# First keys and values with x's row tiles outermost, own_t scaled inside head 0, and part of head 1's keys ahead of the first scores

## The chip, the cores and the metric

The kernel runs on the eight cores of one Trainium2 chip. Each core holds one block of 128 tokens of the sequence as its own and computes the keys and values of all 1024 positions for itself; no core waits for another. The metric is the device time of the slowest core in microseconds (us). TensorE (PE in the profile) multiplies, VectorE (DVE), ScalarE (ACT) and GpSimd (POOL) work elementwise, and SyncE (SP) issues almost all loads.

## The reference, cut to what matters

One layer of an encoder: a mixer of pooling and differential attention, a cross-attention and an MLP, all in float32. The change touches only the front of the mixer:

```python
xn = rmsnorm(h, norm_mix_g[l])
proj = xn @ w_in[l]
q = proj[..., 1024:2048].reshape(B, S, 8, 2, 64)
k = proj[..., 2048:3072].reshape(B, S, 8, 2, 64)
v = proj[..., 3072:].reshape(B, S, 8, 128)
...
s = einsum('bqhmd,bkhmd->bhmqk', q, k) * scale + bias      # two maps per head
p = softmax(where(allowed, s, -1e30))
a = p[:, :, 0] - lam * p[:, :, 1]
out = einsum('bhqk,bkhe->bqhe', a, v)
...
gates = sigmoid(xn @ w_gate[l] + b_gate[l])
```

The pooling branch needs the normed rows of the core's own tokens and of the 16 before them; the kernel holds these as `own_t`.

## The kernel before, in words

**Precision.** Every float32 matrix is split in two: a high part in TensorE's fp32r type (`w_hi`, `x_t_hi`) and the rest (`w_lo`, `x_t_lo`). A product is three matmuls: high by high, and the two mixed ones (`product`, L860 to L862). Weights are handled in units of 128 x 1024 elements (512 KB). For each unit SP loads `w_raw`, POOL or ACT copies it to `w_hi`, DVE subtracts to get `w_lo` (L1622), and TensorE waits for the semaphore `w_lo`. The units of the front are, in order: 0 the keys of head 0; 1 and 2 the values of heads 0 and 1; 3 to 6 and 7 to 10 the two halves of q; 11 the keys of head 1; 12 and 13 the gates' part 0; 14 the keys of head 2; 15 and 16 the gates' part 1; 17 and 18 the values of heads 2 and 3.

**x.** The transposed x (`x_t`, 1024 channels by 1024 positions) has eight row tiles of 128 channels and is loaded in two halves of 512 positions, four loads of 512 KB each (two row tiles by 512 columns). ACT makes `x_t_hi` with the gain (L1270) and squares x (L1277), DVE makes `x_t_lo` (L1679). The projections use x without its RMS factor; the factor is found beside them (squares summed on DVE, then over partitions on TensorE: `sum_squares`, L1010; then DVE and ACT: `x_norm`; then spread along a row by TensorE: `rstd_rows`, L1017) and put on keys, values, q and `own_t` later.

**TensorE's order in the front.** Keys of head 0 for the first half of the positions (all eight row tiles, then the bank is done), values job 0 (two tiles of positions, all eight row tiles), the relative-bias rows, values job 1, the sum of squares of half 0, keys of half 1, `rstd_rows(0)`, values job 2, sum of squares of half 1, q half 0, `rstd_rows(1)`, values job 3, `q_heads(0)`, q half 1, and then the heads. In each head h: scores of map 0, a part of the keys of head h+1, scores of map 1, two more parts of these keys, the transposes of the probabilities, the last part, `attend(h)`, gate part h.

**What sets the order elsewhere.** `_schedule` lists TensorE's steps and gives each its PSUM bank; `split_for(step, ahead=n)` on DVE splits the units that the step needs and, by default, two more, and does it where DVE's own code comes to that step. So moving a step on TensorE moves splits on DVE. POOL's high parts and SP's loads run in the order of the units, with the bias tile of the next head between them: SP loads the bias tile of head 1 when `bias_scores(0, 1)` is done, then the gates' bias (1 MB), then units 15, 16, and so on. All queues are in order.

`bias_scores(h, m)` (DVE, L1759) takes the scores of map m out of PSUM. Both maps use the same pair of banks, so `scores(h, 1)` waits for `bias_scores(h, 0)`, and `scores(h + 1, 0)` for `bias_scores(h, 1)`.

## Time and profile before

| | |
|---|---|
| time of 3 runs, us | 518.15, 518.46, 519.92 (median 518.46) |
| the profiled execution | 518.95 us; span of its slowest core, number 6: 517.1 us |
| spans of the eight cores | 512.7 to 517.1 us; cores 0, 2, 4, 6: 515.9, 516.7, 515.5, 517.1; cores 1, 3, 5, 7: 513.3, 512.7, 513.8, 513.3 |
| busy on core 6 | PE 486.4 us (94%), DVE 367.8 (71%), ACT 283.8 (55%), POOL 86.6 (17%) |
| granted TensorE clock on core 6 | 0.995 of full speed as a mean |
| from memory | 103.75 MB read, 2.66 MB written |

The table is read as follows. TensorE is busy nearly all of the span, so the time is the moment it starts, plus its work, plus the stops in between, plus a tail after its last matmul. The two groups of cores differ in when they start.

The page cuts the span into 40 slices of 12.9 us each; a digit is a busy share in tenths:

```
PE   0799999999999999999999889999999999999994
DVE  0788996784267535672069879989886589987992
DMA  7995517451165513384059699999989799999961
```

The first slice has no matmul at all; the stretch that the change touches is the first seven or eight slices, where DVE is nearly as full as TensorE.

### The profile page before, as it was taken

The numbers are of one execution on the slowest core, as the hardware profiler recorded it, in microseconds if no ns is written. First come the engines' busy times: TensorE is split into PE (matmuls) and PEld (weight loads), VectorE is DVE, ScalarE is ACT, GpSimd is POOL, SyncE is SP. The second block draws the span as 40 slices with busy tenths as digits, with TensorE's granted clock in tenths as the row PEclk, the third lists the DMA queues.
The fourth block names the chain that finished last, engine by engine and source line by source line (L and its number), as shares of the span: only waits on it lengthen the run. The fifth ranks groups of instructions, "written<-read, shape, count | busy, mean of one in ns | idle before, by whom it ended". The sixth has DMA issues, their size and how long they took to land.

```text
span 517.1 us, 7270 instructions; the slowest of 8 cores (512.7 to 517.1 us)
## 1 busy us (share of the span) xinstructions
PE 486.4 (94%) x2810; PEld 421.5 (82%) x2810; DVE 367.8 (71%) x465; ACT 283.8 (55%) x424; POOL 86.6 (17%) x64
## 2 busy tenths in 40 slices
PE   0799999999999999999999889999999999999994
PEld 0588878799888998889989888788888868888883
DVE  0788996784267535672069879989886589987992
ACT  1773344341333114652155879657777479998681
POOL 0204332243140602440123100000100001000110
PEclk9999999999999999999999999999999999999998
DMA  7995517451165513384059699999989799999961
GB/s 166 273 253 174 158 35 208 120 159 42 44 202 133 194 41 84 122 230 137 1 157 315 179 315 326 294 332 315 313 281 310 213 324 308 310 313 300 319 228 41
DMA packets 65347, 106.87 MB, mean 207 GB/s; under 512 B 3321, under 2 KB 25210, under 8 KB 65058
## 3 DMA queue, kind: packets, MB, share of 16 engines
q1 hardware_dynamic: 63874, 103.98, 66.7%
q10 hardware_dynamic: 1440, 2.45, 1.3%
q8 instruction: 22, 0.36, 0.3%
q14 instruction: 11, 0.09, 0.0%
HBM read 103.75 MB, written 2.66 MB: 206 GB/s over the span
## 4 chain that ended last, share of the span: by engine, by line
PE 64%; DVE 19%; issue 6%; ACT 4%; DMA 2%; SPq 2%; POOL 2%; POOLq 0%; DVEq 0%; ACTq 0%
PE bank L860 18%; PE bank L862 18%; PE bank L861 18%; DVE w_lo L1622 11%; PE transpose_banks L885 3%; DMA w_raw<-in_w_in 2%; SPq L713 2%; PE bank L946 1%; PE score_banks L931 1%; PE score_banks L930 1%; PE score_banks L860 1%; DVE x_t_squared L1687 1%; ACT x_t_squared L1277 1%; PE score_banks L862 1%; PE score_banks L861 1%
## 5 line engine op out<-in xcount | busy, mean ns | idle before, releaser
L1622 DVE TENSOR_TENSOR w_lo<-w_raw,w_hi 128x1024 fp32r<-128x1024 f32 x170 | 208.1, 1266 | 16.6 <-POOL w_hi L789 13.2
L1246 ACT ACTIVATE w_hi<-w_raw 128x1024 fp32r<-128x1024 f32 x128 | 127.9, 1051 | 18.5 <-PE bank L862 6.3
L860 PE MATMUL bank<-w_hi,x_t_hi 128*128 128x256 f32 (+1 forms) x288 | 86.9, 302 | 0.5 <-DVE w_lo L1622 0.5
L861 PE MATMUL bank<-w_lo,x_t_hi 128*128 128x256 f32 (+1 forms) x288 | 84.9, 295 | 0.0
L862 PE MATMUL bank<-w_hi,x_t_lo 128*128 128x256 f32 (+1 forms) x288 | 84.9, 295 | 0.0
L789 POOL TENSOR_SCALAR w_hi<-w_raw 128x1024 fp32r<-128x1024 f32 x38 | 47.7, 1263 | 129.2 <-PE bank L862 98.8
L860 PE MATMUL bank<-x_t_hi,w_hi 128*128 128x512 f32 x128 | 51.9, 406 | 18.3 <-DVE x_t_lo L1679 16.5
L860 PEld LDWEIGHTS bank<-w_hi,x_t_hi 128*128 128x128 f32 x288 | 55.1, 191 | 3.3 <-issue 1.1
L861 PEld LDWEIGHTS bank<-w_lo,x_t_hi 128*128 128x128 f32 x288 | 55.1, 191 | 1.5 <-issue 0.5
L862 PEld LDWEIGHTS bank<-w_hi,x_t_lo 128*128 128x128 f32 x288 | 55.1, 191 | 1.3
L1759 DVE CUSTOM_DVE_ANT_0 scores<-score_banks,bias_tile 128x1024 f32<-128x1024 f32 x16 | 19.6, 1224 | 51.1 <-PE score_banks L931 50.4
L862 PE MATMUL bank<-x_t_hi,w_lo 128*128 128x512 f32 x128 | 50.7, 396 | 0.0
L861 PE MATMUL bank<-x_t_lo,w_hi 128*128 128x512 f32 x128 | 50.6, 395 | 0.0
L860 PE MATMUL bank<-w_hi,act_t_hi 128*128 128x512 f32 (+1 forms) x120 | 47.5, 396 | 1.2 <-DVE act_t_lo L1944 0.8
L1308 ACT ACTIVATE values<-bank,rstd 128x256 f32<-128x256 f32 x32 | 13.3, 471 | 61.4 <-PE bank L862 60.8
L862 PE MATMUL bank<-w_hi,act_t_lo 128*128 128x512 f32 (+1 forms) x120 | 46.0, 384 | 0.0
L861 PE MATMUL bank<-w_lo,act_t_hi 128*128 128x512 f32 (+1 forms) x120 | 45.9, 383 | 0.0
L860 PEld LDWEIGHTS bank<-x_t_hi,w_hi 128*128 128x128 f32 x128 | 24.6, 192 | 24.5 <-issue 19.8
L1314 ACT ACTIVATE scores<-scores,neg_max 128x1024 f32<-128x1024 f32 x16 | 18.4, 1153 | 29.2 <-DVE neg_max L1759 29.2
L833 POOL TENSOR_TENSOR rstd<-variance,lambda_parts 128x1 f32<-128x1 f32 (+1 forms) x4 | 6.0, 1490 | 165.7 <-DVE variance L1656 149.9
L1296 ACT ACTIVATE keys_hi_lo<-bank 64x512 fp32r<-64x512 f32 x16 | 9.5, 592 | 39.9 <-DVE bank L1713 39.9
L860 PEld LDWEIGHTS bank<-w_hi,act_t_hi 128*128 128x128 f32 x120 | 22.5, 188 | 8.2 <-issue 1.7
(217 smaller groups left out, 949.2 us busy)
## 6 DMA issues: line engine op xcount, KB each, us to landing
w_raw<-in_w_ff SPq DMA_DIRECT2D x64, 512.0 KB, 12.1
w_raw<-in_w_in SPq DMA_DIRECT2D x32, 512.0 KB, 8.4
w_raw<-in_w_gate SPq DMA_DIRECT2D x16, 512.0 KB, 8.9
w_raw<-in_w_ckv SPq DMA_DIRECT2D x16, 512.0 KB, 13.7
x_t<-in_x_keys_t SPq DMA_DIRECT2D x8, 512.0 KB, 13.3
bias_tile<-row_scratch SPq DMA_DIRECT2D x8, 512.0 KB, 6.0
w_raw<-in_w_b_proj SPq DMA_DIRECT2D x8, 512.0 KB, 11.4
w_raw<-in_w_a_proj SPq DMA_DIRECT2D x8, 512.0 KB, 10.5
```

What stands on the lines that cost most here:

```text
L713: sp.dma_start(XT[half][:, 2 * i:2 * i + 2, :], rows.rearrange("(k p) n -> p k n", p=P)).then_inc(x_loaded[4 * half + i], 16)
L789: nc.gpsimd.tensor_scalar(WH[slot][:], WR[RAW[u][0]][:], 1.0, 1.0, ALU.mult, ALU.mult).then_inc(w_hi, 1)
L860: mm(acc, ah, bh, start=start, stop=False)
L861: mm(acc, ah, bl, start=False, stop=False)
L862: return mm(acc, al, bh, start=False, stop=stop)
L885: ins = nc.tensor.transpose(bank[:, c:c + n], tile, IDN[0:n, 0:n])
L1246: A(WH[slot][:], WR[RAW[high][0]][:], ACT.Copy).then_inc(w_hi_act, 1)
L1296: A(KS[0:DH, 0, r], PS[half][0:DH, :], ACT.Copy)
L1308: ins = A(VS[:, 2 * n:2 * n + 2, :], tiles(PS[BANK["v", pair, j][0]])[:, 2 * i:2 * i + 2, :], ACT.Copy, scale=RS[:, C_X + n:C_X + n + 1])
L1314: A(PM[:, m, :], PM[:, m, :], ACT.Exp, scale=-1.0, bias=NM[:, h % 2, m:m + 1], accum_out=LS[:, h, m:m + 1]).then_inc(exp_done, 1)
L1622: V.tensor_tensor(WL[slot][:], WR[RAW[split][0]][:], WH[slot][:].bitcast(F32), ALU.subtract).then_inc(w_lo, 1)
L1759: signal_free(V.tensor_tensor_reduce(out=PM[:, m, :], in0=SC[:, :], in1=BT[:], scale=-(DH ** -0.5), scalar=3e38, op0=ALU.add, op1=ALU.min, ...
```

## The change

- **Keys and values by row tile.** `first_keys(k)` and `first_values(k)` take one row tile of x through both halves of the positions. The two key banks (0 and 1) and four value banks (2, 3, 6, 7) stay open over all eight row tiles. TensorE's order becomes keys 0, keys 1, then for each k: values k, (bias rows after k = 1 and 2, the sum of squares after k = 6), keys k + 2.
- **Loads.** x is loaded by row tile (128 x 1024, 4 KB a row), unit 0 in two halves of 256 KB, interleaved with the rest.
- **x's work.** ACT and DVE handle a whole row tile (1024 columns) in one instruction; DVE adds up the squares tile by tile into `x_rstd` (`x_sum`). There is one sum of squares, one root and one reciprocal for all eight tiles of positions instead of two.
- **After it.** `rstd_rows(0)`, a unit of q half 0, `rstd_rows(1)`, the rest of q half 0, one unit of q half 1, `q_heads(0)`, the rest, then the first part of head 1's keys, `k_part(1, 0, 0)`, and only then `scores(0, 0)`.
- **Head 0.** Its key parts are shifted by one, and gate part 0 stands ahead of `attend(0)` instead of behind it.
- **own_t.** Its two scaling instructions on DVE move from the q stage to head 0, behind `head_out(0)` and ahead of `bias_scores(1, 0)`.
- `q_low` starts on the first half of `q_hi_twice` as soon as that is there (`q_first_hi`), and the split of unit 11 now stands ahead of it.

```diff
+    first_keys(0)
     first_keys(1)
+    for k in range(KT):
+        first_values(k)
+        if k == 1:
+            bias_rows(0)
+            bias_rows(1)
+        if k == 2:
+            bias_rows(2)
+        if k == KT - 2:
+            _place(("x squares",), 4)
+            _step("x squares")
+        if k + 2 < KT:
+            first_keys(k + 2)
...
             rstd_rows(0)
-            v_job(0, 2)
-            sum_squares(1)
-            half("q", 0, (XOH, XOL))
+            half("q", 0, (XOH, XOL), hi=1)
             rstd_rows(1)
-            v_job(0, 3)
+            half("q", 0, (XOH, XOL), lo=1)
+            half("q", 1, (XOH, XOL), hi=1)
             pe.wait_ge(flip_loaded, 16)
             q_heads(0)
-            half("q", 1, (XOH, XOL))
-
-            for h in range(HEADS - 1):
+            half("q", 1, (XOH, XOL), lo=1)
+
+            k_part(1, 0, 0)
+            scores(0, 0)
+            k_part(1, 0, 1)
+            scores(0, 1)
+            k_part(1, 1, 0)
+            k_part(1, 1, 1)
+            for i in range(2):
+                probs_transposes(0, i)
+            gate(0)
+            attend(0)
+
+            for h in range(1, HEADS - 1):
...
+            first, raw = WH[SPLIT[0][0]], WR[RAW[0][0]]
+            pool.wait_ge(first_loaded, 16)
+            nc.gpsimd.tensor_scalar(first[:, 0:HALF], raw[:, 0:HALF], 1.0, 1.0, ALU.mult, ALU.mult).then_inc(first_hi, 1)
...
+            def x_low(k):
+                dve.wait_ge(x_hi, k + 1)
+                V.scalar_tensor_tensor(out=XTL[:, :, k, :], in0=XT[:, k, :].rearrange("p (h c) -> p h c", h=2),
+                                       scalar=CC[:, V_MIX + k:V_MIX + k + 1],
+                                       in1=XTH[:, :, k, :].bitcast(F32), op0=ALU.mult,
+                                       op1=ALU.subtract).then_inc(x_lo, 1)
+
+            def x_sum(k):
+
+                dve.wait_ge(x_squared, k + 1)
+                if k > 1:
+                    dve.wait_ge(x_summed, k - 1)
+                V.tensor_tensor(XRSTD[:], XTSQ[0][:] if k == 1 else XRSTD[:], XTSQ[k % 3][:], ALU.add).then_inc(x_summed, 1)
...
+            split_for("k", 1, 0, 0, ahead=0)
             q_low(0)
-            split_for("q", 1, 3, ahead=1)
             split_for("scores", 0, 0, ahead=0)
...
                 head_out(h)
+                if h == 0:
+                    dve.wait_ge(own_t, 1)
+                    V.tensor_tensor(XR[:], XR[:], XRSTD[:, S - XW:S].unsqueeze(1).broadcast_to([P, KT, XW]),
+                                    ALU.mult).then_inc(own_t, 1)
+                    dve.wait_ge(own_t, 2)
+                    V.tensor_scalar(XR[:, :, 0:HALO], XR[:, :, 0:HALO], HON, None, ALU.mult).then_inc(own_t, 1)
```

How the order changes is shown at three places. First SP's queue at the very start, before (unit 0 is `w_raw_105`, units 1 and 2 are `w_raw_106` and `w_raw_107`):

```order
L706 DMA w_raw_105<-in_w_in 128x8x128
L713 DMA x_t_59<-in_x_keys_t 128x2x512 x4
L706 DMA w_raw_106<-in_w_in 128x4x256
L719 DMA bias_table<-in_bias_table 32x1160
L706 DMA w_raw_107<-in_w_in 128x4x256
L713 DMA x_t_60<-in_x_keys_t 128x2x512 x4
```

and in the changed kernel:

```order
L739 DMA x_t<-in_x_keys_t 128x1024
L744 DMA w_raw_105<-in_w_in 128x4x128
L739 DMA x_t<-in_x_keys_t 128x1024
L733 DMA w_raw_106<-in_w_in 128x4x256
L739 DMA x_t<-in_x_keys_t 128x1024
L744 DMA w_raw_105<-in_w_in 128x4x128
L739 DMA x_t<-in_x_keys_t 128x1024
L754 DMA bias_table<-in_bias_table 32x1160
L739 DMA x_t<-in_x_keys_t 128x1024
L733 DMA w_raw_107<-in_w_in 128x4x256
L739 DMA x_t<-in_x_keys_t 128x1024 x3
```

What the first matmul needs is now the first row tile of x and half of unit 0, instead of all of unit 0 and the first two row tiles of one half.

Second, DVE's queue at the end of the q stage, before (`q_lo_twice` is `q_low(0)`, the row behind it is unit 11's split, and the two `own_t` rows are its scaling):

```order
L1822 TENSOR_TENSOR own_t<-own_t,x_rstd 128x1152
L1622 TENSOR_TENSOR w_lo_136<-w_raw_108,w_hi_135 128x1024
L1826 TENSOR_SCALAR own_t<-own_t,columns 128x8x16
L1622 TENSOR_TENSOR w_lo_113<-w_raw_160,w_hi_109 128x1024
L1837 TENSOR_TENSOR q_lo_twice<-transpose_banks,q_hi_twice 64x4x128 x4
L1622 TENSOR_TENSOR w_lo_114<-w_raw_161,w_hi_110 128x1024
L1846 TENSOR_SCALAR edge_factors<-rows 128x4 x16
```

and in the changed kernel:

```order
L1692 TENSOR_TENSOR w_lo_115<-w_raw_108,w_hi_111 128x1024
L1692 TENSOR_TENSOR w_lo_116<-w_raw_160,w_hi_112 128x1024
L1692 TENSOR_TENSOR w_lo_114<-w_raw_161,w_hi_110 128x1024
L1925 TENSOR_TENSOR q_lo_twice<-transpose_banks,q_hi_twice 64x4x128 x4
L1934 TENSOR_SCALAR edge_factors<-rows 128x4 x16
```

The scaling has left this place, and unit 11 is split ahead of `q_low(0)`.

Third, DVE's queue at the end of head 0, before (`bank<-bank,x_rstd` is `k_scale`, `keys_hi_lo` is `k_low`, `attn_out` is `head_out(0)`, `w_raw_107` is unit 14, `scores,neg_max` is `bias_scores(1, 0)`):

```order
L1713 TENSOR_TENSOR bank<-bank,x_rstd 128x512
L1746 TENSOR_TENSOR keys_hi_lo<-bank,keys_hi_lo 64x512
L1747 TENSOR_TENSOR keys_hi_lo<-bank,keys_hi_lo 64x512
L1779 TENSOR_SCALAR attn_out<-bank 128x128
L1622 TENSOR_TENSOR w_lo_113<-w_raw_107,w_hi_109 128x1024
L1759 ISA scores,neg_max<-score_banks,bias_tile 128x1024
```

and in the changed kernel (`w_raw_108` is unit 15):

```order
L1778 TENSOR_TENSOR bank<-bank,x_rstd 128x512
L1811 TENSOR_TENSOR keys_hi_lo<-bank,keys_hi_lo 64x512
L1812 TENSOR_TENSOR keys_hi_lo<-bank,keys_hi_lo 64x512
L1692 TENSOR_TENSOR w_lo_116<-w_raw_107,w_hi_112 128x1024
L1692 TENSOR_TENSOR w_lo_114<-w_raw_108,w_hi_110 128x1024
L1844 TENSOR_SCALAR attn_out<-bank 128x128
L1962 TENSOR_TENSOR own_t<-own_t,x_rstd 128x1152
L1965 TENSOR_SCALAR own_t<-own_t,columns 128x8x16
L1824 ISA scores,neg_max<-score_banks,bias_tile 128x1024
```

Two splits, one of them that of unit 15, now stand ahead of `head_out(0)`, and the scaling of `own_t` between it and `bias_scores(1, 0)`. Before, unit 15 was split behind `bias_scores(1, 0)`.

## Rows read from the trace of the kernel before

**Rows 1.** The cores: span and mean granted TensorE clock.

```profile
core 3: 512.7 us, clock 0.996
...
core 6: 517.1 us, clock 0.995
```

**Rows 2.** Waits of PE on core 6: total us, times, longest us.

```profile
PE bank L860 <- DVE x_t_lo L1679: 16.5, 1, 16.5
PE bank L860 <- DVE w_lo L1622: 5.2, 9, 1.4
...
PE score_banks L1017 <- DVE rstd_diagonal L1706: 0.5, 1, 0.5
PE score_banks L930 <- DVE q_lo_twice L1837: 0.4, 1, 0.4
```

**Rows 3.** Waits of PE on core 3, before its first matmul.

```profile
PE bank L860 <- DVE x_t_lo L1679: 12.5, 1, 12.5
```

**Rows 4.** Timeline of PE, core 6: start us, us, instruction, idle before.

```profile
16.51 0.77 PE L860 MATMUL bank<-x_t_hi,w_hi 128*128 128x512 f32 x1 [16.51 <-DVE x_t_lo L1679]
...
21.32 0.40 PE L860 MATMUL bank<-x_t_hi,w_hi 128*128 128x512 f32 x1
...
26.40 0.39 PE L860 MATMUL bank<-w_hi,x_t_hi 128*128 128x256 f32 x1 [0.48 <-DVE w_lo L1622]
...
74.49 0.47 PE L860 MATMUL bank<-x_t_hi,w_hi 128*128 128x512 f32 x1 [0.86 <-DVE w_lo L1622]
...
77.77 0.39 PE L930 MATMUL score_banks<-keys_hi_lo,q_hi_twice 128*128 128x512 f32 x1
78.00 0.39 PE L931 MATMUL score_banks<-keys_hi_lo,q_lo_twice 128*128 128x512 f32 x1
...
96.27 0.39 PE L930 MATMUL score_banks<-keys_hi_lo,q_hi_twice 128*128 128x512 f32 x1
```

**Rows 5.** Timeline of POOL, core 6: high parts of units 0 and 1.

```profile
12.49 1.04 POOL L789 TENSOR_SCALAR w_hi<-w_raw 128x1024 fp32r<-128x1024 f32 x1 [12.06 <-DMA w_raw<-in_w_in]
21.29 1.22 POOL L789 TENSOR_SCALAR w_hi<-w_raw 128x1024 fp32r<-128x1024 f32 x1 [7.75 <-DMA w_raw<-in_w_in]
```

**Rows 6.** Timeline of ACT, core 6: the first load of x used.

```profile
14.85 1.33 ACT L1270 ACTIVATE x_t_hi<-x_t,columns 128x512 fp32r<-128x512 f32 x2 [12.15 <-DMA x_t<-in_x_keys_t]
```

**Rows 7.** One stretch of core 6: us, busy by engine, clock, DMA share, GB/s.

```profile
0.00:8.00 8.00, 0.00 (x0) 0.00 (x0) 0.55 (x5) 1.49 (x2) 0.20 (x4) 1.00 0.53 102
```

**Rows 8.** Timeline of DVE, core 6: work on x in the front.

```profile
15.61 1.41 DVE L1679 SCALAR_TENSOR_TENSOR x_t_lo<-x_t,columns,x_t_hi 128x512 fp32r<-128x512 f32 x2 [0.73 <-ACT x_t_hi L1270]
...
28.59 1.23 DVE L1689 TENSOR_TENSOR x_t_squared<-x_t_squared 128x1024 f32<-128x1024 f32 x1
```

**Rows 9.** Timeline of DVE, core 6: scaling of own_t, then head 0.

```profile
64.01 1.36 DVE L1822 TENSOR_TENSOR own_t<-own_t,x_rstd 128x1152 f32<-128x1152 f32 x1
...
66.42 1.07 DVE L1826 TENSOR_SCALAR own_t<-own_t,columns 128x128 f32<-128x128 f32 x1
...
78.43 1.23 DVE L1759 CUSTOM_DVE_ANT_0 scores<-score_banks,bias_tile 128x1024 f32<-128x1024 f32 x1
...
90.94 0.29 DVE L1779 TENSOR_SCALAR attn_out<-bank 128x128 f32<-128x128 f32 x1
91.26 2.02 DVE L1622 TENSOR_TENSOR w_lo<-w_raw,w_hi 128x1024 fp32r<-128x1024 f32 x1
```

**Rows 10.** Timeline of POOL, core 6: high parts of units 15 and 16.

```profile
89.73 1.06 POOL L789 TENSOR_SCALAR w_hi<-w_raw 128x1024 fp32r<-128x1024 f32 x1 [1.39 <-DMA w_raw<-in_w_gate]
91.16 1.05 POOL L789 TENSOR_SCALAR w_hi<-w_raw 128x1024 fp32r<-128x1024 f32 x1 [0.37 <-DMA w_raw<-in_w_gate]
```

**Rows 11.** Timeline of core 2: bias_scores(0, 1), then the high part of unit 15.

```profile
78.65 1.22 DVE L1759 CUSTOM_DVE_ANT_0 scores<-score_banks,bias_tile 128x1024 f32<-128x1024 f32 x1 [0.15 <-PE score_banks L931]
...
90.82 1.05 POOL L789 TENSOR_SCALAR w_hi<-w_raw 128x1024 fp32r<-128x1024 f32 x1 [2.14 <-DMA w_raw<-in_w_gate]
```

314 lines of the change are left out of this document (181 added, 133 removed).

## The prediction, made before the changed kernel ran

> **What bounds the kernel now.** I read the cores first, then the waits of TensorE, then its timeline up to the second head, and last the queues of DVE, POOL and SP in that stretch. The slowest core ends 4.4 us after core 3 [rows 1], and that is its late start: its first matmul runs at 16.5 us [rows 2, 4], core 3's at 12.5 [rows 3]. So a later or earlier start goes through to the end, and I take the same of any shift in the front. Behind the start TensorE stands still for only 5.2 us on `w_lo` in nine pieces and twice for about half a microsecond [rows 2]. The work that has to be done does not change: the same matmuls, in another order. What can be won is the start, the stops in the front, and what the slow first matmuls lose.
>
> **The start.** Before, the first matmul needs unit 0 and the first two row tiles of x. Of each load I read when the engine that waits for it goes on. Unit 0 is in at 12.49 [rows 5], the first x load at 14.85 [rows 6], unit 1, five 512 KB loads after unit 0, at 21.29 [rows 5]. That is 1.76 us for each 512 KB, with the first one as late as 12.5. I put the new loads on this line: x's tile 0 at 12.5, half of unit 0 at 13.4 to 13.7 (half of the 2.36 us between the first two landings is 1.2), I take 13.6; tile 1 at 15.2, unit 1 at 17.0, tile 2 at 18.8, the other half of unit 0 at 19.6, tile 5 near 27. Then come the half high part on POOL, 0.52 (half of 1.04 [rows 5]), the half low part on DVE, 0.7 (a little over half of the 1.23 of 1024 columns [rows 8]), and only behind it in DVE's queue x's low part, 1.4 (two of 512 columns take 1.41 [rows 8]): 13.6 + 0.1 + 0.5 + 0.7 + 1.4 = 16.3. The start is won by 0.2 us, no more, since DVE now does two things in a row after the last load. The bound below: no load can land before its bytes have moved. Tile 0, half of unit 0 and the columns are 0.87 MB, and 8 us moved 0.82 MB [rows 7]; so 8.3 + 2.7 = 11.0 at the earliest, 5 us sooner. Above: a whole unit's time behind the first, 14.9 + 2.7 = 17.6. I stay at 16.3, near the landings.
>
> The Trainium skill (DMA: Bandwidth & Descriptors, "Why small descriptors are slow") says that each packet carries a small fixed overhead, so that joining pieces pays only up to 256 bytes. By it the change from pieces of 512 bytes and 2 KB to 4 KB wins nothing here, and the start stays at 16.3; no row before shows 4 KB pieces in the front.
>
> **Within the row tiles.** Once started, TensorE takes 6 x 0.23 (start to start of wide matmuls, [rows 4]) = 1.4 us for a tile's keys and 24 x 0.12 (half the columns, half of 0.23) = 2.9 for its values, 4.3 a tile, against 1.76 to load one and 1.4 + 1.2 = 2.6 on DVE [rows 8]. So no load is waited for. The first value matmul comes 4.8 us after the start (the first twelve wide matmuls, 16.51 to 21.32 [rows 4]), at 21.1; unit 1 is split by 17.0 + 1.0 + 1.2 = 19.3. The slow first matmuls cost what they did, 4.8 - 12 x 0.23 = 2.0 us, since the first twelve are again wide and TensorE does not stop among them. One place is tight: DVE takes the third bias row out only after TensorE's values 2, and behind it stand an addition, unit 2's split and x's low part 5, 0.5 + 1.2 + 1.2 + 1.4 = 4.3, against 1.4 + 2.9 of TensorE: I book 0.3.
>
> **From there to the end of scores(0, 1).** Before: 16.51 to 78.23 (last matmul of the scores at 78.00 plus 0.23 [rows 4]), 61.7 us. In it stand 0.48 and 0.86 on `w_lo` [rows 4], 0.5 on the diagonals and 0.4 on `q_low` [rows 2], 2.3 together, and at each of the four a modelled end hides another 0.16 (0.39 against 0.23 [rows 4]), 0.6. These go: one sum of squares is through DVE and ACT while TensorE does values 7 (2.9), the diagonals included; unit 11's split stands ahead of `q_low`; and the new filler, a key part of 2.8 (74.49 to 77.3, twelve wide matmuls), hides `q_low`. DVE's own queue has 2.4 us less there (`own_t`, [rows 9]). If that cover fails, `q_low` (four of 0.7) is late again and costs up to 1. Added is one key part in front of scores(0, 1), 2.75. So 61.7 - 2.9 + 0.3 + 2.75 = 61.85, and scores(0, 1) end at 16.3 + 61.85 = 78.15.
>
> **Head 0, where the gain is spent.** From the end of scores(0, 1) TensorE took 96.27 - 78.23 = 18.0 us to come to scores(1, 1) [rows 4]; one key part of that now lies ahead, so 15.3 are left: at 93.4, 2.9 us before today's 96.27. But scores(1, 1) wait for `bias_scores(1, 0)`, and DVE's queue there is now: unit 14, unit 15, `head_out(0)`, two `own_t` instructions, `bias_scores(1, 0)`. Unit 15 is loaded behind the bias tile of head 1 and the gates' 1 MB, which SP issues only when `bias_scores(0, 1)` is done. Before, that was 79.66 (78.43 + 1.23 [rows 9]) and POOL could begin on unit 15 at 89.73 [rows 10]: 10.1 us; on core 2 it was 90.82 - 79.87 = 10.95 [rows 11]. Nothing in this line is touched by the change. So: 78.15 + 0.15 + 1.25 = 79.55; unit 15 in at 89.65; high part 1.06 to 90.7; split 1.23 to 91.95; `head_out` 0.29; `own_t` 1.36 and between 0.25 and 1.07 [rows 9] (`head_out` has as many elements and takes 0.29 [rows 9], so 1.07 looks like a wait), I take 0.7; `bias_scores` 1.23. That is 95.55 when nothing disturbs DVE.
>
> POOL will be on units 16 and 17 then. Before, unit 15's neighbour in DVE's queue took 2.02 us instead of 1.23 while POOL ran from 91.16 to 92.21 [rows 9, 10]. I add half of one POOL instruction, 0.5: 96.05, and scores(1, 1) start 0.1 later, at 96.1. The Trainium skill (SBUF — State Buffer, "Who interferes with whom") calls this an exclusive lock between a DVE instruction with two SBUF inputs and GpSimd, held for the whole instruction. The trace agrees, as far as the one split of 2.02 shows. By the rule the split and the first `own_t` could each stand a whole POOL instruction; without it scores(1, 1) start at 95.6.
>
> **The sum.** 96.1 against 96.27: 0.2 us won, where 2.9 had been free. Behind it nothing differs: the order of the heads is the same, and TensorE waits next for `w_lo` some 170 us later, in a stage that loads by freed slots and so shifts along. 518.95 (the profiled execution) - 0.2 = 518.75; this execution lies 0.5 above the median of the runs, so on their scale 518.46 - 0.2, about 518.2. Its own range: start 15.6 to 17, unit 15 up to 0.85 later, `own_t` 0.4 either way, `q_low` up to 0.5: 517.2 to 519.9.
>
> **Rivals.**
> *B, the first loads land earlier.* x's first tile comes as 128 long rows instead of 1024 short ones, and half a unit is half the bytes. For it: in 8 us 0.82 MB had moved [rows 7], nearly what the new start needs, while unit 0's 0.52 MB landed only at 12.49, so the landing is late for another reason than bytes. Against: that reason (some part of the transfer lagging) need not depend on the length of a row. TensorE's gain is then capped by unit 1, the third and a half load. At two thirds of the 5 us bound, 3 us sooner, all of it goes through, as core 3 shows [rows 1]; scores(0, 1), SP's issue and unit 15 all shift with it: 518.2 - 3.0 = 515.2.
> *C, unit 15 is not waited for in head 0*, because its load or its split comes in time. Then TensorE runs on and the 2.7 us between 93.4 and 96.1 are won: 515.5. Against it stands that 10.1 us is a load time seen twice, and DVE's queue is in order.
> *D, slower: POOL and DVE collide at head 0.* Unit 15 lands 10.95 after instead of 10.1 (0.85), and the split and `own_t` each stand behind a whole POOL instruction (2 x 1.05 [rows 10], 1.5 over the 0.5 booked): scores(1, 1) at 98.45, 2.35 us later than in A, and the time 518.2 + 2.35, about 520.6. It decides as soon as DVE's split of unit 15 ends after 93.2: from there the kernel is slower than before.
> *E, the change does not do what it says:* TensorE stops between row tiles, and after a stop its matmuls are slow again, as at the start. With 4.3 us of work against 1.76 of loading this has little for it; each stop of a microsecond costs one. I fold it into the slow side.
>
> **How the numbers follow.** A 0.55, B 0.24, C 0.07, D with E 0.14. About 0.3% (1.55 us) is what a measurement of this kernel tells from no change, so faster is below 516.9 and slower above 520.0. Faster: B mostly (0.22), C (0.06), the edge of A (0.04): 0.32. Slower: most of D (0.10) and the edge of A (0.02): 0.12. Same: 0.56. The range leaves out a tenth at each end: down to 514.8, through most of B and C, and up to 520.3.
>
> **What would show it.** Right: first matmul on the even cores at 15.6 to 17; no stop over 0.5 us between it and scores(0, 1); scores(0, 1) ending near 78; one new stop of 2.5 to 3.5 us before scores(1, 1), released by `bias_scores(1, 0)`, with DVE's split of unit 15 released by POOL and POOL by the load. Wrong at the start: POOL's first instruction before 12 us. Wrong in head 0: `head_out(0)` right behind attend's end, and no stop there. Wrong in between: a stop at `q_low` or at `w_lo` of a q unit, which would be DVE's queue being full.

## The result, and the profile after

The changed kernel takes 520.39 us (median of ten runs, 519.40 to 522.97), the kernel before in the same rounds 518.47: a ratio of 1.0038, 95% interval 1.0028 to 1.0049. It is slower by 2 us, about 0.4%. The prediction said 518.2, in a range up to 520.3. (Executions in which a whole group of four cores ran slowed are left out of all times and counts here.)

A second, later measurement of both gives 1.0036 (1.0016 to 1.0057). Below, "the mark" is TensorE's stop of 1.35 us on `w_lo` near 295 us (289 to 305 by kernel and core), which every core of every kernel has; it separates the front from the last part. The cores, same view as [rows 1]:

```profile
core 0: 518.0 us, clock 0.992
core 1: 513.3 us, clock 0.997
core 2: 515.4 us, clock 0.989
core 3: 518.7 us, clock 0.990
core 4: 515.1 us, clock 0.992
core 5: 519.1 us, clock 0.992
core 6: 517.8 us, clock 0.993
core 7: 514.5 us, clock 0.994
```

Before, the slowest core was 6 with 517.1; now it is 5, which had 513.8. The granted clock is lower on all but core 1. Which cores start late changes from execution to execution: a second profile of the kernel before (before_again) has its early starts on cores 0, 3, 4 and 7 and not on the odd ones, with a mean start of 14.07 us instead of 14.48. So a single core before and after is an example, and the means over the cores carry the account. The waits of TensorE on core 6, as in [rows 2] (total us, times, longest):

```profile
PE bank L903 <- DVE x_t_lo L1748: 12.0, 2, 11.5
PE score_banks L973 <- DVE neg_max L1824: 4.8, 1, 4.8
PE bank L903 <- DVE w_lo L1692: 3.9, 7, 1.4
PE bank L903 <- DVE act_t_lo L2038: 0.8, 1, 0.8
```

The start wait has gone from 16.5 to 11.5, a new wait of 4.8 stands before scores(1, 1), and `w_lo` has lost 1.3. The timeline of TensorE on the same core answers [rows 4]:

```profile
11.52 0.76 PE L903 MATMUL bank<-x_t_hi,w_hi 128*128 128x512 f32 x1 [11.52 <-DVE x_t_lo L1748]
...
73.16 0.39 PE L974 MATMUL score_banks<-keys_hi_lo,q_lo_twice 128*128 128x512 f32 x1
...
88.57 0.39 PE L905 MATMUL bank<-x_t_hi,w_lo 128*128 128x512 f32 x1
93.81 0.69 PE L973 MATMUL score_banks<-keys_hi_lo,q_hi_twice 128*128 128x512 f32 x1 [4.85 <-DVE neg_max L1824]
94.30 0.63 PE L974 MATMUL score_banks<-keys_hi_lo,q_lo_twice 128*128 128x512 f32 x1
...
96.43 0.63 PE L905 MATMUL bank<-x_t_hi,w_lo 128*128 128x512 f32 x1
...
98.03 0.39 PE L904 MATMUL bank<-x_t_lo,w_hi 128*128 128x512 f32 x1
98.25 0.39 PE L905 MATMUL bank<-x_t_hi,w_lo 128*128 128x512 f32 x1
```

The first matmul comes 5.0 us sooner on this core. Scores(0, 1) end at 73.16 + 0.23 = 73.39, 61.87 after it (61.85 were predicted). Scores(1, 1) come at 93.81, only 2.46 sooner than before. And behind that stop a wide matmul follows the last by 0.43 us (93.81 to 96.43 are six steps in 2.62) instead of 0.23: TensorE runs at the lower of its two levels, 1.2 GHz. The views by stretch show it; columns are us, busy time of PE, PEld, DVE, ACT and POOL, granted clock, DMA share, GB/s. Core 6:

```profile
90.00:94.00 4.00, 0.19 (x1) 0.20 (x2) 3.72 (x4) 0.59 (x3) 2.54 (x2) 0.99 0.10 34
94.00:98.00 4.00, 4.00 (x11) 3.15 (x11) 2.18 (x3) 1.94 (x3) 0.00 (x0) 0.58 0.00 0
98.00:102.00 4.00, 4.00 (x19) 3.23 (x18) 2.52 (x5) 1.51 (x4) 0.00 (x0) 1.00 0.52 88
```

and core 1, whose stop was 2.47 us long:

```profile
94.00:98.00 4.00, 4.00 (x20) 3.29 (x19) 3.75 (x7) 1.25 (x2) 0.00 (x0) 1.00 0.59 160
```

What made the stop is in DVE's queue on core 6 (answers [rows 9]), where `own_t`'s scaling is L1962 and L1965, and in POOL's. The first row of POOL is its start on unit 0 (answers [rows 5]), the others answer [rows 10]:

```profile
73.58 1.23 DVE L1824 CUSTOM_DVE_ANT_0 scores<-score_banks,bias_tile 128x1024 f32<-128x1024 f32 x1
...
88.30 1.23 DVE L1692 TENSOR_TENSOR w_lo<-w_raw,w_hi 128x1024 fp32r<-128x1024 f32 x1 [2.48 <-POOL w_hi L825]
89.56 0.29 DVE L1844 TENSOR_SCALAR attn_out<-bank 128x128 f32<-128x128 f32 x1
89.77 1.87 DVE L1962 TENSOR_TENSOR own_t<-own_t,x_rstd 128x1152 f32<-128x1152 f32 x1
91.67 0.95 DVE L1965 TENSOR_SCALAR own_t<-own_t,columns 128x128 f32<-128x128 f32 x1
92.53 1.21 DVE L1824 CUSTOM_DVE_ANT_0 scores<-score_banks,bias_tile 128x1024 f32<-128x1024 f32 x1
```

```profile
8.76 0.62 POOL L851 TENSOR_SCALAR w_hi<-w_raw 128x512 fp32r<-128x512 f32 x1 [8.32 <-DMA w_raw<-in_w_in]
...
81.46 2.37 POOL L830 TENSOR_TENSOR bias_tile<-bias_tile,mask 128x1024 f32<-128x1024 f32 x1 [13.95 <-DMA bias_tile<-row_scratch]
87.22 1.05 POOL L825 TENSOR_SCALAR w_hi<-w_raw 128x1024 fp32r<-128x1024 f32 x1 [3.39 <-DMA w_raw<-in_w_gate]
88.57 3.97 POOL L825 TENSOR_SCALAR w_hi<-w_raw 128x1024 fp32r<-128x1024 f32 x2 [0.30 <-DMA w_raw<-in_w_gate]
```

The queue is the one that was predicted, and POOL's first instruction on unit 0 stands at 8.76, before the 12 us that were named as the sign of a wrong start. Unit 15 is in 87.22 - 74.81 = 12.4 us after `bias_scores(0, 1)` (9.7 to 12.4 on the eight cores, 10.8 as a mean; 10.1 predicted; in the kernel before 8.5 to 10.9, 9.7 as a mean), and the two `own_t` rows take 2.82 instead of 2.06.

The last part holds a loss that nobody had booked. From the mark to the end takes 219.7 to 220.0 us on all eight cores before; after, 219.9 to 220.2 on five and 221.7, 222.2 and 221.2 on cores 3, 5 and 6. On core 5, the slowest, TensorE stops in it for `act_t_lo` and `w_lo`, and by 350.69 it is 2.3 of its 2.4 us behind its own trace of before:

```profile
347.07 0.50 PE L903 MATMUL bank<-w_hi,act_t_hi 128*128 128x512 f32 x1 [1.24 <-DVE act_t_lo L1733]
350.69 0.47 PE L903 MATMUL bank<-w_hi,act_t_hi 128*128 128x512 f32 x1 [0.60 <-DVE w_lo L1692]
```

and behind these stands ACT, whose queue waits for the loads of `w_out`; core 4, its neighbour, has one such wait of 0.91:

```profile
339.57 1.06 ACT L1329 ACTIVATE w_hi<-w_raw 128x1024 fp32r<-128x1024 f32 x1 [3.17 <-DMA w_raw<-in_w_out]
342.50 1.06 ACT L1329 ACTIVATE w_hi<-w_raw 128x1024 fp32r<-128x1024 f32 x1 [1.87 <-DMA w_raw<-in_w_out]
344.75 1.06 ACT L1329 ACTIVATE w_hi<-w_raw 128x1024 fp32r<-128x1024 f32 x1 [1.19 <-DMA w_raw<-in_w_out]
```

The account, as means over the eight cores of the two profiled executions:

| | before | after | difference |
|---|---|---|---|
| first matmul | 14.48 | 11.05 | -3.43 |
| from there to scores(1, 1) | 79.47 | 81.65 | +2.18 (new stop +3.7, the rest -1.5) |
| from there to the mark | 201.04 | 203.15 | +2.11 (clock) |
| from the mark to the end | 219.81 | 220.65 | +0.84 |
| span | 514.79 | 516.49 | +1.70 |

On the slowest core it is less start and more late loss. Core 5 against its own before: start -1.90, scores(1, 1) +1.14 in all, then +1.75 (clock), +2.4 (late): 513.8 becomes 519.1.

### The profile page after: what moved, and what is told of

Its sections match the earlier page's. It is cut to its first block, busy times and chain, and to the rows that moved or that the text cites. A ratio compares the mean times of both kernels' runs of the same rounds, so it can differ in the third digit from the quotient of the medians.

```text
span 519.1 us, 7247 instructions; the slowest of 8 cores (513.3 to 519.1 us)
## 1 busy us (share of the span) xinstructions
PE 488.6 (94%) x2810; PEld 423.2 (82%) x2810; DVE 362.7 (70%) x457; ACT 282.1 (54%) x407; POOL 96.0 (18%) x65
## 4 chain that ended last, share of the span: by engine, by line
PE 66%; DVE 13%; issue 7%; DMA 6%; POOL 4%; ACT 2%; SPq 0%; POOLq 0%; DVEq 0%; ACTq 0%
PE bank L903 18%; PE bank L905 17%; PE bank L904 17%; DVE w_lo L1692 8%; DMA w_raw<-in_w_out 3%; PE transpose_banks L928 3%; DMA x_t<-in_x_keys_t 3%; POOL natural L884 2%; PE bank L989 1%; PE score_banks L903 1%; PE score_banks L904 1%; PE score_banks L905 1%; PE score_banks L973 1%; PE score_banks L974 1%; PE transpose_banks L903 1%
## 5 line engine op out<-in xcount | busy, mean ns | idle before, releaser
L1692 DVE TENSOR_TENSOR w_lo<-w_raw,w_hi 128x1024 fp32r<-128x1024 f32 x168 | 203.4, 1258 | 4.9 <-ACT w_hi L1329 2.6
L903 PE MATMUL bank<-w_hi,x_t_hi 128*128 128x256 f32 (+1 forms) x256 | 76.9, 300 | 0.2 <-DVE w_lo L1862 0.2
L905 PE MATMUL bank<-w_hi,x_t_lo 128*128 128x256 f32 (+1 forms) x256 | 75.9, 296 | 0.0
L904 PE MATMUL bank<-w_lo,x_t_hi 128*128 128x256 f32 (+1 forms) x256 | 75.9, 296 | 0.0
L903 PEld LDWEIGHTS bank<-w_hi,x_t_hi 128*128 128x128 f32 x256 | 49.0, 191 | 1.9 <-DVE w_lo L1862 0.6
L904 PEld LDWEIGHTS bank<-w_lo,x_t_hi 128*128 128x128 f32 x256 | 49.0, 191 | 1.3
L905 PEld LDWEIGHTS bank<-w_hi,x_t_lo 128*128 128x128 f32 x256 | 48.9, 191 | 1.3
L1391 ACT ACTIVATE values<-bank,rstd 128x256 f32<-128x256 f32 x28 | 11.7, 472 | 57.6 <-PE bank L905 57.6
L905 PEld LDWEIGHTS bank<-x_t_hi,w_lo 128*128 128x128 f32 x128 | 24.9, 194 | 5.5
## 6 DMA issues: line engine op xcount, KB each, us to landing
w_raw<-in_w_gate SPq DMA_DIRECT2D x16, 512.0 KB, 10.7
```

The costliest lines, as they stand in the source:

```text
L903: mm(acc, ah, bh, start=start, stop=False)
L904: mm(acc, ah, bl, start=False, stop=False)
L905: return mm(acc, al, bh, start=False, stop=stop)
L1391: ins = A(VS[:, 2 * n:2 * n + 2, :], tiles(PS[BANK["v", pair, j][0]])[:, 2 * i:2 * i + 2, :], ACT.Copy, scale=RS[:, C_X + n:C_X + n + 1])
L1692: V.tensor_tensor(WL[slot][:], WR[RAW[split][0]][:], WH[slot][:].bitcast(F32), ALU.subtract).then_inc(w_lo, 1)
```

## The experiments

The table gives for each kernel the time, its ratio to the kernel before in the same rounds, and of its profiled execution the means over the cores: first matmul, start of scores(1, 1), the mark, the span; last, the cores that take over 221 us from the mark to the end.

| kernel | us | ratio (95%) | first matmul | scores(1, 1) | mark | span | late |
|---|---|---|---|---|---|---|---|
| before | 518.46 | | 14.48 | 93.95 | 294.99 | 514.79 | 0 |
| before_again | 518.36 | | 14.07 | 93.56 | 294.61 | 514.45 | 0 |
| after | 520.39 | 1.0038 (1.0028-1.0049) | 11.05 | 92.70 | 295.85 | 516.49 | 3 |
| after_again | 521.98 | 1.0036 (1.0016-1.0057) | 11.36 | 93.33 | 296.44 | 517.05 | 2 |
| e1_unit15_late | 517.9 (2 runs) | | 11.66 | 91.04 | 292.33 | 513.28 | 3 |
| e2_own_t_gap | 519.03 | 0.9981 (0.9952-1.001) | 11.27 | 91.17 | 292.39 | 513.15 | 2 |
| e3_both | 516.02 | 0.9919 (0.9900-0.9938) | 11.55 | 89.61 | 290.74 | 511.55 | 3 |
| e4_rows_only | 518.27 | 0.9978 (0.9937-1.002) | 11.40 | 91.77 | 292.81 | 513.85 | 3 |
| g1_gates_late | 519.74 | 0.9981 (0.9967-0.9995) | 11.54 | 91.97 | 293.93 | 514.09 | 1 |
| g2_gain_late | 514.79 | 0.9893 (0.9869-0.9917) | 11.12 | 89.54 | 290.61 | 510.91 | 2 |
| g3_unit0_first | 519.14 | 0.9974 (0.9953-0.9996) | 12.09 | 90.40 | 291.42 | 513.11 | 4 |
| g4_x_short_rows | 515.52 | 0.9909 (0.9887-0.9931) | 11.16 | 88.65 | 289.80 | 510.50 | 2 |
| b1_before_x_pairs | 528.97 | 1.0172 (1.0115-1.0228) | 12.75 | 102.45 | 303.51 | 524.25 | 3 |
| b2_before_unit0_halves | 519.99 (1 run) | | 11.70 | 93.38 | 294.46 | 514.86 | 1 |
| k1_unit0_whole | 515.95 | 0.9956 (0.9939-0.9972) | 12.88 | 91.15 | 292.20 | 512.36 | 1 |
| k2_before_gain_late | 518.53 | 1.0001 (0.9991-1.0011) | 13.77 | 93.74 | 294.75 | 514.76 | 0 |
| m1_stop_filled | 519.16 | 1.0019 (1.0010-1.0028) | 10.88 | 92.75 | 293.94 | 514.24 | 2 |
| h_best | 514.48 | 0.9902 (0.9868-0.9935) | 11.20 | 89.29 | 290.33 | 510.16 | 1 |

The kernels were measured in groups, at different times and not all on one chip, and the kernel before was measured in each: 520.3 beside e1 to e4, 520.2 beside g1 to g4, 519.6 beside after_again, b1, b2 and h_best, 518.4 beside k1, k2 and before_again, 518.3 beside m1. Across groups only ratios are compared.

### The stop in head 0: e1 to e4 and g1

e1_unit15_late puts the split of unit 15 back behind `bias_scores(1, 0)`:

```diff
             def head_out(h):
-                finished("attend", h)
+                if h == 0:
+                    split_for("attend", 0, ahead=1)
+                    dve.wait_ge(tensor_done, DONE["attend", 0])
+                else:
+                    finished("attend", h)
```

> The changed kernel, but head_out(0) no longer splits unit 15 ahead of itself; the split falls behind bias_scores(1, 0), as in the kernel before. Theory W (the loss is DVE waiting in its queue for unit 15's load, ahead of head_out(0) and bias_scores(1, 0)): in core 6's trace of the changed kernel unit 14 is split by 85.8; then head_out 0.3, own_t 1.4 to 1.9 and 0.3 to 0.9, bias_scores 1.2 give scores(1, 1) at 89.3 to 90.2 instead of 93.8, the stop of TensorE shrinks from 4.85 to 0.5 to 1.4 us, and the granted clock stays full in the 4 us behind it (0.58 in the changed kernel, about 2 us lost). Time 520.4 - 4 - 2 = about 514.4. Rival O (own_t is what holds bias_scores(1, 0)): only 1 us or less is won, 519.5. Rival M (the gain is given back in the stage from 270 us on, which is full of loads): scores(1, 1) come early, but the time is 517 or more, with new waits of TensorE between 290 and 400.

e2_own_t_gap moves the two `own_t` instructions to where DVE waits anyway, behind `bias_scores(0, 1)`:

```diff
                 bias_scores(h, 1)
+                if h == 0:
+                    dve.wait_ge(own_t, 1)
+                    V.tensor_tensor(XR[:], XR[:], XRSTD[:, S - XW:S].unsqueeze(1).broadcast_to([P, KT, XW]),
+                                    ALU.mult).then_inc(own_t, 1)
...
                 combine(h)
...
                 head_out(h)
-                if h == 0:
-                    dve.wait_ge(own_t, 1)
...
```

> The changed kernel, with own_t's two scaling instructions behind bias_scores(0, 1), where DVE waits 1.3 us for the exponentials, instead of between head_out(0) and bias_scores(1, 0). Unit 15 is still split ahead of head_out(0). Theory W: unit 15's split still ends near 89.5 on core 6, then head_out and bias_scores(1, 0): scores(1, 1) at 91.2, a stop of 2.3 instead of 4.85 us. If a stop that short leaves the granted clock at full (core 1 of the changed kernel stopped 2.5 us and kept it), 2.6 + 2 are won: 515.8; if the clock falls all the same, 517.8. Rival O: the stop is gone and the time near 514.

e3_both is both edits.

> Both edits at once: unit 15 split behind bias_scores(1, 0), own_t scaled behind bias_scores(0, 1). Theory W: no stop before scores(1, 1) (88.9 on core 6, against 96.3 in the kernel before). If all of that reaches the end: 518.5 - 7.4 = 511.1. If the second loss of the changed kernel (cores 3, 5 and 6 take 1.1 to 2.2 us more than before between 345 and 360 us, behind a late load of w_out) is there as well: 513 to 513.5. Rival M: 517 or more.

e4_rows_only keeps the row-tile order of the first keys and values, and gives head 0, unit 11's split and `own_t` the old order back.

> Only the first part of the change: keys and values by row tile with its loads and the order up to q half 1. Head 0, the place of unit 11's split and of own_t are as in the kernel before. Theory W: the front's gain is all of the start's (11.5 instead of 16.5 on core 6) and of the stops among the first keys and values (about 1), and q_low and unit 11 cost up to 1.5 again: scores(1, 1) near 90, 6 us earlier than before; time 512 to 513.5, or 1 to 2 more with the second loss. A rival: the head 0 part is worth more than 1.5 us when it does not wait, then e4 is that much above e3.

Measured: the stop before scores(1, 1), 3.7 us as a mean in the changed kernel, is 0.6 to 1.2 on seven cores and under 0.6 on one in e1; 1.3 to 2.0 on five and under 0.6 on three in e2; and gone in e3. From scores(1, 1) to the mark it takes 201.1 to 201.3 as a mean in all three, so with the long stop the low clock goes too. TensorE's only wait over 0.3 us in e3 between 60 and 100 us on core 6 is another one, `keys_hi_lo` ahead of scores(1, 0):

```profile
PE score_banks L973 <- DVE keys_hi_lo L1812: 0.6, 1, 0.6
```

and both halves of the remedy can be read in DVE's queue there. `own_t` takes 1.36 and 0.29 in the gap, and the split of unit 15, released by POOL, stands behind `bias_scores(1, 0)`:

```profile
75.48 1.36 DVE L1951 TENSOR_TENSOR own_t<-own_t,x_rstd 128x1152 f32<-128x1152 f32 x1
76.87 0.29 DVE L1954 TENSOR_SCALAR own_t<-own_t,columns 128x128 f32<-128x128 f32 x1
...
85.54 1.23 DVE L1692 TENSOR_TENSOR w_lo<-w_raw,w_hi 128x1024 fp32r<-128x1024 f32 x1
86.80 0.29 DVE L1848 TENSOR_SCALAR attn_out<-bank 128x128 f32<-128x128 f32 x1
87.01 1.22 DVE L1824 CUSTOM_DVE_ANT_0 scores<-score_banks,bias_tile 128x1024 f32<-128x1024 f32 x1
88.15 0.08 DVE L1824 DVE_READ_ACCUMULATOR2_ANT neg_max<- 128x1 f32 x1
88.47 1.23 DVE L1692 TENSOR_TENSOR w_lo<-w_raw,w_hi 128x1024 fp32r<-128x1024 f32 x1 [0.24 <-POOL w_hi L825]
```

So the stop is made by these two things in DVE's queue, and with both moved the changed kernel is 0.8% faster than the kernel before. The times expected of e1 to e4 were 1 to 6 us too low. The kernel before itself takes 2 us more in this group; and the late loss, which e3's and e4's expectations named at 1 to 2 us, e1's only as rival M and e2's not at all, stands on two or three cores of each. So e1 bears out theory W for the stop, and rival M for the total (517.9); its scores(1, 1) come at 91.63 on core 6, not by 90.2. e2's stop is shorter than the 2.3 us expected of it, 1.1 as a mean. In e4 the win is 0.2%, unclear: the old order of the q stage, which starts 3.1 us sooner here, now stops 1.2 us for `q_lo_twice` and 0.9 for `w_lo`. Scores(1, 1) come 2.2 us later than in e3_both and the mark 2.1, so the new order behind the row tiles is worth having as far as the mark; in the total the two intervals touch.

g1_gates_late takes the load ahead of unit 15 away: `dma_start(GATE, ...)` stands behind `load_units` of head 1 (units 15 to 18) and not behind `load_bias(1)`.

> The changed kernel with one edit: SP issues the load of the gates' bias (1 MB, first used near 110 us) behind units 15 to 18 instead of ahead of them. Theory (the megabyte ahead of unit 15 makes its high part late): the high part of unit 15 starts 8 to 9.5 us after the end of bias_scores(0, 1) instead of 9.7 to 12.4; the stop before scores(1, 1) shrinks from 2.5 to 4.85 us on the eight cores to 1 to 2, the granted clock stays at 1.00 behind it (it fell to 0.58 on core 6), and the stop of PE near 297 us, which stands at 295.85 as a mean of the cores, comes at 292 to 293: about 3 us faster than the changed kernel, ratio to the kernel before 0.994 to 0.997. Rival (unit 15 is late because the memory or the bias tile ahead of it is slow, whoever else loads): the lag stays near 11.5, the stop at 3.5, ratio 1.004.

It came in part: the mark is 1.9 us sooner than in the changed kernel where 3 to 4 were expected, and the ratio is 0.9981 where 0.994 to 0.997 were. Unit 15's high part starts 6.6 us after `bias_scores(0, 1)` on core 0, 9.3 on core 1 and 10.2 on core 5 (9.7 to 12.4 before the edit). The stop falls from 3.7 to 2.0 as a mean, the far end of the 1 to 2 expected: it is 1.11 us on three cores where unit 15 is no longer waited for, and 2.46 to 2.50 on three where it isn't either, but where DVE itself is slower (2.0 on core 4, and 3.5 on core 5, where POOL is still late). Core 1:

```profile
85.40 3.60 DVE L1693 TENSOR_TENSOR w_lo<-w_raw,w_hi 128x1024 fp32r<-128x1024 f32 x2
89.03 0.29 DVE L1845 TENSOR_SCALAR attn_out<-bank 128x128 f32<-128x128 f32 x1
89.23 1.88 DVE L1963 TENSOR_TENSOR own_t<-own_t,x_rstd 128x1152 f32<-128x1152 f32 x1
```

Two splits take 3.60 instead of 2.46, with POOL's high parts at 86.17 to 89.91 beside them. The queue itself (two splits, `head_out`, `own_t`, `bias_scores`) is too long for the time that TensorE needs, whoever loads what. The low clock follows only the four longer stops (202.5 to 202.9 us to the mark; 201.2 on the other four).

### The clock: m1

m1_stop_filled does the twelve matmuls of `k_part(2, 0, 0)` twice, so that TensorE works where it stood:

```diff
+                again = range(4) if (h, half, part) == (2, 0, 0) else ()
+                for k in again:
+                    product(acc, wh[:, k, :], wl[:, k, :], XTH[:, half, k, :], XTL[:, half, k, :], k == 0, k == 3)
                 for k in range(4 * part, 4 * part + 4):
```

> The changed kernel, with the twelve wide matmuls of k_part(2, 0, 0), which stand between scores(1, 0) and scores(1, 1), done twice: 2.8 us more work for TensorE, put where it stands still. The result is the same. DVE's queue, the load of unit 15 and the moment at which scores(1, 1) may start are not touched. Theory A (the stop costs twice: itself, and the clock behind it): scores(1, 1) start at the same time as in the changed kernel, 92.7 to 93.6 as a mean, after a stop of 0 to 2 us; the granted clock stays at 1.00 behind it; from there to PE's stop near 295 us takes 201.1 us on all cores instead of 202.6 to 204.2, and the kernel is about 2 us faster for doing more work: ratio 0.9985 to 1.001 instead of 1.0036. Theory B (the clock falls for another reason, or the slow matmuls are not what is lost): 202.6 to 204.2 again, ratio 1.0036 or more.

Theory A. Scores(1, 1) start at 92.75 (92.70 in the changed kernel), and from there to the mark it is 201.1 to 201.3 on every core, instead of up to 204.2. Core 6:

```profile
90.00:94.00 4.00, 2.35 (x11) 1.64 (x10) 3.31 (x4) 0.62 (x1) 2.13 (x2) 1.00 0.03 10
94.00:98.00 4.00, 4.00 (x19) 3.33 (x18) 3.12 (x6) 1.86 (x4) 0.00 (x0) 1.00 0.21 12
```

The clock stays at 1.00, and the kernel does 2.8 us more work in less time: the mark comes 1.9 us sooner, and the ratio goes from 1.0038 and 1.0036 to 1.0019. That is 1 us of the 2 expected (0.9985 to 1.001), and two cores have the late loss here too; but up to the mark the theory holds on all eight cores. The stop cost twice, itself and 2 us behind it.

### The start: g3, g4, b1, b2, k1

g3_unit0_first is e3_both with both halves of unit 0 ahead of x; g4_x_short_rows is e3_both with each row tile of x in two loads of 512 columns.

> e3_both with the start's loads in the old order: both halves of unit 0 (1024 rows of 512 bytes) ahead of x's first row tile. Theory A (unit 0's short rows at the head of the queue hold up what stands behind them, and the first matmul then needs 1 MB instead of 0.75): the first matmul comes at 14 to 15 us as a mean of the cores instead of 11.55, as in the kernel before (14.48), and the time is 2.5 to 3 us above e3_both. Theory B (x's long rows made the start early): the first matmul stays at 11.5 to 12.5, the time within 1 us of e3_both.

> e3_both with each row tile of x loaded as two pieces of 512 columns (rows of 2 KB, as in the kernel before) instead of one of 1024 (4 KB). Theory B (the row length made the start early): the first matmul comes at 13.5 to 15 us as a mean instead of 11.55, the time 2 to 3 us above e3_both. Theory A (the order at the head of the queue): it stays at 11.5 to 12, and the time within 0.7 us of e3_both.

Neither is the cause of the early start. The first matmul moves from 11.55 to 12.09 and 11.16. (g3 is 3 us slower than e3_both by its ratio all the same: 0.7 of it stands at the mark, and four of its cores lose 2.1 to 4.0 in the last part.) The Trainium skill (DMA: Bandwidth & Descriptors, "Why small descriptors are slow") says that joining pieces pays only up to 256 bytes; for 2 KB against 4 KB the runs agree, 11.16 against 11.55.

b1_before_x_pairs is the kernel before with the two column halves of a pair of row tiles loaded one behind the other; b2_before_unit0_halves is the kernel before with unit 0 as two loads:

```diff
-            load_units(0, 1)
+            for i, loaded in enumerate((first_loaded, w_loaded[RAW[0][0]])):
+                rows = t["w_in"][i * HALF:(i + 1) * HALF, UNITS[0][2]:UNITS[0][2] + P]
+                sp.dma_start(unit_view(WR[RAW[0][0]], 0)[:, 4 * i:4 * i + 4, :],
+                             rows.rearrange("(k p) n -> p k n", p=P)).then_inc(loaded, 16)
```

> The kernel before with the order of x's eight loads alone changed: the two column halves of a pair of row tiles follow each other, where before all four loads of the first half of the columns come first. The load that the first matmul waits for is the same one, at the same place in the queue. Theory H (loads that read only one half of each 4 KB row are slow as long as nothing reads the other half): the first matmul comes at 12 to 13 us as a mean of the cores instead of 14.48, and the first 8 us move 1.2 MB or more on core 0 instead of 0.81. Rival U (unit 0 as one load of 1024 short rows holds them up): the first matmul stays at 14 to 15. TensorE will stand later in the first keys, since row tiles 4 to 7 of the first half come later, so the time says nothing. From PE's stop near 295 us to the end: 219.7 to 219.9 us on all cores if the kernel before is free of the late loss as such; 221.5 or more on some if its profile was merely a lucky one.

> The kernel before with unit 0 loaded in two halves of 256 KB, one behind the other, and nothing else changed. Theory U (one load of 1024 short rows is what is slow): the first matmul comes at 12 to 13 us as a mean of the cores instead of 14.48. Theory H (x's half rows): it stays at 14 to 15. The late stretch as in b1.

k1_unit0_whole is the other way about, e3_both with unit 0 in one load.

> e3_both with unit 0 loaded in one piece of 512 KB (1024 rows of 512 bytes) behind x's first row tile, instead of two halves with other loads between them; all else as in e3_both. b2_before_unit0_halves cut the kernel before's mean start from 14.48 to 11.70 by halving this load alone. Theory U (one load of 1024 short rows is slow to come in and holds up those behind it): the first matmul comes at 13 to 14.5 us as a mean of the cores instead of 11.55. Rival (only the bytes that the first matmul needs count, 0.25 MB more at about 280 GB/s): 12.2 to 12.6.

b2 gives 11.70 in a kernel that is otherwise the old one: 2.8 of the 3.4 us, or 2.1 to 2.8 if the other two profiles with the old start are taken in (14.07 in before_again, 13.77 in k2). In the old order this sooner start alone buys little: the mark comes 0.5 us sooner, since TensorE then waits up to 2.7 us at a time for `w_lo`. POOL on core 0, waiting for all of unit 0 in both, before and in b2:

```profile
12.84 1.05 POOL L789 TENSOR_SCALAR w_hi<-w_raw 128x1024 fp32r<-128x1024 f32 x1 [12.40 <-DMA w_raw<-in_w_in]
```

```profile
7.26 1.05 POOL L793 TENSOR_SCALAR w_hi<-w_raw 128x1024 fp32r<-128x1024 f32 x1 [6.82 <-DMA w_raw<-in_w_in]
```

The same bytes from the same rows are in 5.6 us sooner as two loads. As a mean over the cores, POOL starts on unit 0 at 10.7 before and at 6.7 in b2. k1 loses 1.3 us of start against e3_both, less than the 1.5 that its theory asked for and more than the 0.7 to 1.0 of its rival. b1 wins 1.7, on four cores only (11.0 to 12.1; the others stay at 14.1 to 14.4); its total says nothing, as TensorE stops 7 us among the first keys. Its mean of 12.75 lies in the range of theory H and outside that of rival U, but H's other sign is missing: core 0 moves 0.78 MB in the first 8 us (97 GB/s), not 1.2. In the kernels with one load at the head of the queue the cores fall into groups: POOL starts on unit 0 at 5.6 to 6.3, 8.5 to 9.9 or 10.9 to 12.8 us (5.6, 5.7, 8.5, 9.2 and four at 12.1 to 12.7 in k2_before_gain_late), and the four early cores of b1 are those at 5.7 to 8.9. So that loading unit 0 in two pieces brings most of the early start is shown by b2. Whether the order of x's halves adds to it is not, since one profile of b1 can't be told from a lucky mix of groups; and it stays open what about the single load is slow (its size, its count of rows or its place at the head) and why a core falls into one group or another.

### The late loss: g2, k2, before_again

g2_gain_late is e3_both with the final gain's load (0.5 MB, needed from 491 us) behind the units of w_out and the cross attention; k2_before_gain_late is the same edit in the kernel before, and before_again is the kernel before as it is.

```diff
-            sp.dma_start(FG[:], t["final_norm_g"].partition_broadcast(P)).then_inc(final_gain_loaded, 16)
-            load_units(FIRST["out", 0], len(UNITS))
+            load_units(FIRST["out", 0], FIRST["up", 0])
+            sp.dma_start(FG[:], t["final_norm_g"].partition_broadcast(P)).then_inc(final_gain_loaded, 16)
+            load_units(FIRST["up", 0], len(UNITS))
```

> e3_both with one edit: the load of the final gain (0.5 MB, used from 491 us on), which SP issues at 323 us ahead of w_out's eight units, goes behind the loads of w_out and of the cross attention. In e3_both, from PE's stop near 291 us to the end takes 219.8 to 220.3 us on five cores and 221.6 to 222.5 on three (1, 3, 5); the kernel before has 219.7 to 219.9 on all eight. Theory A (w_out's units come late because the queue is full, and 0.5 MB ahead of them is what is missing: 1.7 us at 305 GB/s): the three cores lose at most 0.5 us, the slowest core's span falls from a mean of 514.2 to 512.5, the time to 514.3. Theory B (the rate itself sinks where two cores sit in the same phase, so that a shorter queue is not enough): some cores still take 221.5 to 222.5, the time stays at 515.8 to 516.3.

> The kernel before with one edit: the final gain loaded behind the cross attention's units, as in g2_gain_late. Theory A (the late stretch, where w_out's units come in late on some cores, costs the kernel before as well, and its one profile was a lucky one): its time falls by 0.7 to 1.5 us, ratio 0.997 to 0.9987. Theory B (the kernel before is free of it): ratio 0.9995 to 1.0005.

> The kernel before as it is, for a second profile of it. Theory A (late loss in it too): at least one core takes 221 us or more from PE's stop near 295 us to the end, where the first profile has 219.7 to 219.9 on all eight. Theory B: 219.7 to 219.9 on all eight again.

The kernel before is free of it: 219.7 to 220.0 on all cores in both profiles, and the edit gives it nothing (1.0001). In e3_both it gives about 0.3% at most (0.9893 against 0.9919, intervals that overlap), with two cores still at 221.7 and 221.8, between its two theories. So a late loss of 1 to 4 us stands on one to four cores of every kernel with new loads at the start and on none of the three profiles with the old ones, and shortening the queue removes part of it at most. That the front runs sooner is not what brings it: b1 reaches the mark 8.5 us later than the kernel before, and has three such cores, one with 4.2 us.

Where it falls has a pattern. Take the cores in pairs (0 and 1, 2 and 3, ...) and the distance of their marks. Over all 18 profiles, 14 pairs are 3.4 us or more apart, and none of their cores loses a microsecond. Of the 58 closer ones, the seven of before, before_again and k2 lose nothing, and of the other 51 the later core loses more than 1 us in 32, the earlier one in 6. (The 3.4 us were picked with these numbers in view.) The DMA engines are full in that stretch in all kernels; in the changed kernel core 5 moves less than it did. Before and after, 300 to 345 us:

```profile
300.00:345.00 45.00, 44.24 (x262) 37.70 (x261) 39.28 (x43) 34.85 (x42) 0.00 (x0) 1.00 0.97 302
```

```profile
300.00:345.00 45.00, 44.20 (x271) 38.03 (x270) 37.31 (x39) 31.80 (x36) 0.00 (x0) 1.00 0.98 294
```

The Trainium skill (HBM Reference, "Specifications (TRN2)") says that the two cores of a pair share the bandwidth of their memory domain, and asks that a change bound by DMA be measured with both running. The trace has both running: the pair of cores 4 and 5 moves 315 + 294 = 609 GB/s there in the changed kernel, and 324 + 302 = 626 in the one before; but the pair of cores 0 and 1, which loses nothing, also goes from 624 to 614. That two cores in the same phase disturb each other is what I take from the pattern of the marks. It is not shown: no run here moves one core against the other, and it does not say why the seven close pairs with the old start lose nothing.

### All edits together: h_best

h_best is g2_gain_late with g1's later load of the gates' bias.

> The changed kernel with four edits together: unit 15 split behind bias_scores(1, 0), own_t scaled behind bias_scores(0, 1), the gates' bias loaded behind units 15 to 18, the final gain loaded behind the cross attention's units. If the edits add up: no stop before scores(1, 1), the granted clock at 1.00 there, PE's stop near 291 us at 290 to 291 as a mean of the cores, one or two cores with 1 to 2 us of late loss, time 513.5 to 515, ratio to the kernel before 0.987 to 0.991. If the gates' bias adds nothing once unit 15 isn't waited for (my expectation), it equals g2_gain_late within 0.5 us.

It equals g2_gain_late, as expected: once unit 15 isn't waited for, the gates' bias is in nobody's way. Both are faster than the kernel before by 1.0%, and than the changed one by 1.4%.

## Why the prediction was wrong

**The start: the step that put the new loads "on this line" of 1.76 us for each 512 KB failed.** 16.3 was predicted for core 6, 11.5 measured, near the bound of 11.0. The prediction saw that 0.82 MB had moved in 8 us while 0.52 MB of unit 0 landed at 12.5, wrote that the landing is late "for another reason than bytes", and then kept that reason in the new start. Most of it was the load of unit 0 in one piece (b2), and the change had halved it. Rival B named the right event and had 0.24; its ground, long rows of x at the head of the queue, was wrong (g3 and g4), its other ground, half a unit, right.

**Row tiles and q stage: held.** 61.85 predicted, 61.87 measured on core 6. The terms: no stop on the diagonals or `q_low`, none over 0.5 up to scores(0, 1) on core 6. Small ones of 0.6 to 1.2 for `x_t_lo` near 20 us stand on other cores and in other runs, where 0.3 had been booked.

**Head 0: the mechanism held, two terms were too small.** The new stop is where and behind what it was said to be, with unit 15's split released by POOL and POOL by the load; it is 4.85 us on core 6 and 3.7 as a mean, where 2.5 to 3.5 were named. But the load's lag was 12.4 and not 10.1 on core 6, and `own_t` took 2.82 and not 2.06; against these stand the 0.5 us booked for a collision on the split, which took its 1.23 undisturbed on core 6. Why the lag grew by 1 us as a mean is open; g1 shows only that the megabyte ahead of unit 15 is part of the lag. On core 4 the lag was as predicted (about 10 us), its split took 2.05, and the stop was 3.5 us all the same. The second term is POOL's doing: `own_t` at 89.77 lies in POOL's two high parts, which take 3.97 instead of 2.1. The Trainium skill (SBUF — State Buffer, "Who interferes with whom") says that a DVE instruction with two SBUF inputs and a GpSimd instruction that reads SBUF shut each other out, and one of the kind of `tensor_scalar` and GpSimd too where it runs in a mode that takes both port pairs. The trace agrees: L1962 with two inputs takes 1.87 against 1.36 in the gap (e3_both), and L1965 takes 0.95 beside POOL, to the end of POOL's row, and 0.29 alone. The 1.07 us of this instruction in [rows 9], which the prediction took for a wait, are the same thing: on all eight cores of the kernel before POOL works beside the whole of it. On the scale of the stop: 20.42 us from the end of scores(0, 1) to scores(1, 1), where 17.95 were predicted and 18.04 had been.

**The clock was not in the forecast at all.** The prediction knew that the first matmuls are slow and priced a further such loss only for stops between row tiles (E). For its own new stop of 2.7 us it booked nothing. That is 1.7 us on core 6 and 2.1 as a mean, and m1 shows that the stop is what brings it.

**"In a stage that loads by freed slots and so shifts along": failed.** The last part did not shift along on three cores. This is 2.4 us on the core that sets the time, and its cause stays open. (The next stop of over 0.2 us stood 201 us behind scores(1, 1), not some 170.)

**The side.** Start -3.4, the rest of the front -1.5, stop +3.7, clock +2.1, late +0.8 are +1.7 as means. Two gains that were undersized or right met three losses, one undersized and two left out. Rival D named 520.6, close to the measured 520.39, by one of these, the collision of POOL and DVE with a late unit 15; but it put scores(1, 1) at 98.45, and they came at 93.81. Its number fits by chance. (Two of its figures are off by a little: two POOL instructions are 1.6 over the 0.5 booked, not 1.5; and the bound of 11.0 that the start is held against is 5.5 us sooner than 16.5, not 5.)

## What to carry to other kernels

When a transfer lands later than its bytes explain, that gap is a term of its own: find out with one small run (here, the load in two pieces) before keeping it in the new schedule. A wait put in front of TensorE costs its length and can cost the slow matmuls behind it, so price both (here 1.5 to 3.1 us behind all but one of the stops of 2.46 us and more, 0.7 at most behind those of 1.1 to 2.0), and look first for a place in the same queue where the other engine idles anyway, or behind the instruction that TensorE waits for: one move of each kind turned 0.4% slower into 0.8% faster. And look at the stages behind the change on every core: a stage at full DMA load did not simply shift along.

## What was not expected of the hardware

- One load of 512 KB in 1024 rows of 512 bytes at the head of the queue let POOL start at 9.8 to 10.7 us as a mean (three profiles), two loads of half the size at 6.7, both in.
- After a stop of 2.47 us core 1 of the changed kernel kept its clock; after stops of 2.46 to 2.50 us three cores of g1_gates_late and three of after_again did not, and lost 1.5 to 1.8 us to the mark.
- DVE's one-input `TENSOR_SCALAR` of 128 columns took 0.95 us beside POOL, 0.29 alone.
- From 300 to 345 us all cores' DMA engines are full (share 0.96 to 1.02 in all 18 profiles). With new loads at the start the later core of a pair whose marks lie within 3.4 us often lost 1 to 4 us; no core of a pair farther apart lost one.
